# Hybrid diffusion trunk: LRU input weights loaded two channels ahead, slots in order of release, modulation groups spread, another order of the gelu projections

### What is the reference?

```python
for l in range(DEPTH):                       # 2 layers, D_MODEL 1024
    mod = silu(cond) @ w_mod + b_mod         # 6 * 1024: shift, scale, gate for both sub-layers
    h = rmsnorm(x, norm1_g) * (1 + sc1) + sh1
    zx, zg, zf, zc, zs, zgate = split(h @ w_in)
    xc = dwconv1d(zx, lru_conv_w, 4 taps)    # branch A: bidirectional RG-LRU, 8 channel blocks of 128
    r, i = sigmoid(block_diag(xc, wa) + ba), sigmoid(block_diag(xc, wx) + bx)
    log_a = -8 * r * softplus(-lam); a = exp(log_a)
    u = sqrt(1 - exp(2 * log_a)) * (i * xc)
    h_dir = associative_scan(a, u)           # forward and backward
    y_a = (gelu(zg) * (h_f + h_b)) @ lru_out
    y_b = real(fft2(zf, 4 groups of 128)) @ fourier_out
    y_c = silu(layernorm(dwconv1d(za * sigmoid(zb), 31 taps))) @ conf_out
    y_d = (bs * dwconv1d(cs * xs, 3 taps)) @ sc_out
    x = x + g1 * (sum(sigmoid(zgate) * [y_a, y_b, y_c, y_d]) @ w_o)
    h2 = rmsnorm(x, norm2_g) * (1 + sc2) + sh2
    uf = dwconv(h2 @ ffn_up); ff_a, ff_v = split(uf)
    x = x + g2 * ((gelu(ff_a) * ff_v) @ ffn_down)
y = rmsnorm(x, final_g)
```

### Which lines change?

Four things change. (1) `lru_weights` is split: the slice of w_in for channel c + 2 is asked for at the beginning of GpSimd's round c, the gate weights of channel c + 1 where they were. (2) The slots of `ws` go by order of release: the n-th tile takes the slot of the tile that is released as the (n - 4)th. A first pass over the program counts the order. (3) Modulation groups 4 to 9 stand one by one between the Fourier groups, 10 and 11 behind the second Fourier step; the load queue follows. (4) The gelu projections run in the order `ZG_ORDER`, with block 2 of both column groups last, in both layers; the squares, column sums and roots of the norm in front of them in layer 0 move with it. The arithmetic stays.

```diff
--- before.py
+++ after.py
@@ -41,8 +41,8 @@
 
 
 
-    def __init__(self, nc, ctx, known):
-        self.nc, self.ctx, self.known = nc, ctx, known
+    def __init__(self, nc, ctx, known, slots):
+        self.nc, self.ctx, self.known, self.slots = nc, ctx, known, slots
         self.sems, self.count, self.now = {}, {}, {}
 
     def sem(self, name):
@@ -88,6 +88,37 @@
 
         i = self.m.look(("turn", self.name) + key, 0) - self.size
         return None if i < 0 else self.m.known[("freed", self.name) + self.m.known[("whose", self.name, i)]]
+
+
+class Slots(Ring):
+
+
+    def free(self, mark, *key):
+        super().free(mark, *key)
+        self.m.now[("order", self.name, key)] = len([k for k in self.m.now if k[:2] == ("order", self.name)])
+
+    def slot(self, *key):
+        return self.m.slots.get((self.name,) + key, 0)
+
+    def take(self, *key):
+        super().take(*key)
+        return self.slot(*key)
+
+    def before(self, *key):
+        whose = self.m.slots.get(("from", self.name) + key)
+        return self.m.look(("freed", self.name) + whose, None) if whose else None
+
+
+def share_out(now, name, size):
+
+    slots = {}
+    freed = sorted((n, k[2]) for k, n in now.items() if k[:2] == ("order", name))
+    taken = sorted((n, k[2:]) for k, n in now.items() if k[:2] == ("turn", name))
+    for n, key in taken:
+        whose = None if n < size else freed[n - size][1]
+        slots[("from", name) + key] = whose
+        slots[(name,) + key] = n if whose is None else slots[(name,) + whose]
+    return slots
 
 
 class Waits:
@@ -106,6 +137,7 @@
 
 
 BLOCKS = (0, 1, 2)
+ZG_ORDER = ((2, 0), (2, 1), (3, 0), (3, 1), (2, 2), (3, 2))
 CONF_GROUPS = [(0, 9), (9, 9), (18, 9), (27, 4)]
 FFN_TAPS = [(kr, kc) for kr in range(3) for kc in range(3)]
 UNITS = ("F", "B", "P")
@@ -160,13 +192,15 @@
     for g in range(5):
         if g < 4:
             out += [("zf", g, b, 8) for b in BLOCKS]
+        if l == 0:
+            out += [("mod", m, 0, 4) for m in ((4 + g,) if g < 4 else (8, 9))]
         if g:
             out.append(("st2p", g - 1, 0, 4))
         if g < 4:
             out += [("st1", g, b, 2) for b in BLOCKS]
+    out += [("st2", g, hh, 16) for hh in range(2) for g in range(4)]
     if l == 0:
-        out += [("mod", g, 0, 3) for g in range(4, 12)]
-    out += [("st2", g, hh, 16) for hh in range(2) for g in range(4)]
+        out += [("mod", m, 0, 4) for m in (10, 11)]
     out += [("zb", c, b, 8) for c in range(4) for b in BLOCKS]
     out += [("za", c, b, 8) for c in range(4) for b in BLOCKS]
     return out
@@ -197,11 +231,11 @@
 
 
 def build_nc():
-    counted = program(None)[1]
-    return program(counted)[0]
-
-
-def program(known):
+    slots = share_out(program(None, {})[1], "ws", 4)
+    return program(program(None, slots)[1], slots)[0]
+
+
+def program(known, slots):
     nc = bass.Bass("TRN2", target_bir_lowering=False)
 
     def din(name, shape):
@@ -236,7 +270,7 @@
         def sb(name, shape, dt):
             return ctx.enter_context(nc.sbuf_tensor(name, list(shape), dt))
 
-        M = Marks(nc, ctx, known)
+        M = Marks(nc, ctx, known, slots)
         hT = sb("hT", [128, 8, 1536], BF16)
         X = sb("X", [128, 12288], F32)
         AM = sb("AM", [128, 44800], BF16)
@@ -308,7 +342,7 @@
 
         PL4 = Ring(M, "psl", 4)
         PF4 = Ring(M, "psf", 4)
-        WS = Ring(M, "ws", 4)
+        WS = Slots(M, "ws", 4)
         WX = Ring(M, "wx", 2)
         BD = Ring(M, "bd", 2)
         DG = Ring(M, "dg", 2)
@@ -370,11 +404,14 @@
             for g_ in (2, 3, 4):
                 q_std((l_, "in", g_), w_in[l_], g_ * 512)
             if l_ == 0:
-                for g_ in range(4, 12):
+                for g_ in range(4, 10):
                     q_std(("mod", 0, g_), w_mod[0], g_ * 512)
             for hh_ in range(2):
                 q_std((l_, "dftc", hh_), dftc_d, hh_ * 512)
                 q_std((l_, "dfts", hh_), dfts_d, hh_ * 512)
+            if l_ == 0:
+                for g_ in (10, 11):
+                    q_std(("mod", 0, g_), w_mod[0], g_ * 512)
             for g_ in (6, 5):
                 q_std((l_, "in", g_), w_in[l_], g_ * 512)
             for hh_ in range(2):
@@ -463,17 +500,18 @@
                                          rhs=rhs[lo:hi], start=first and i_ == 0, stop=last and i_ == n - 1)
                 return i
 
-            def gelu_zg(l, g):
-                ws = weights(l, "in", g)
-                for b in BLOCKS:
+            def gelu_zg(l):
+                for g, b in ZG_ORDER:
+                    ws = weights(l, "in", g)
                     for jj in range(4):
                         c = 4 * (g - 2) + jj
                         proj(ps[:, take_f("zg", l, c, b), :], ws, jj, l, 1, b).then_inc(*M.up("zg_ps", l, c, b))
-                        if g == 2 and b == 0 and jj == 0 and l:
+                        if (g, b, jj) == (2, 0, 0) and l:
                             ones(l, 1, 2, range(4, 8))
-                    if g == 2 and b < 2 and l == 0:
-                        ones(0, 1, b + 1, range(8))
-                WS.free(("zg_ps", l, c, b), l, "in", g)
+                    if (g, b) == (2, 0) and l == 0:
+                        ones(0, 1, 2, range(8))
+                    if b == 2:
+                        WS.free(("zg_ps", l, c, b), l, "in", g)
 
             def zx(l, c):
                 s = WX.slot(l, c)
@@ -733,10 +771,10 @@
             ones(0, 1, 0, range(8))
             for g in range(4):
                 mod_group(0, g)
+            ones(0, 1, 1, range(8))
             for l in range(DEPTH):
-                gelu_zg(l, 2)
+                gelu_zg(l)
                 zx(l, 0)
-                gelu_zg(l, 3)
                 lru_conv(l, 0)
                 zx(l, 1)
                 for c in range(8):
@@ -1011,22 +1049,18 @@
                              func=AF.Silu).then_inc(*M.up("scond", ci))
             squares(0, 1, 0, range(8))
             root(0, 1, 0)
+            squares(0, 1, 1, range(8))
             scaled(0, 1, 0)
-            squares(0, 1, 1, range(8))
-            gelu_zg(0, 2, 0)
             root(0, 1, 1)
             scaled(0, 1, 1)
             squares(0, 1, 2, range(8))
+            gelu_zg(0, 2, 0)
+            root(0, 1, 2)
             gelu_zg(0, 2, 1)
-            root(0, 1, 2)
             scaled(0, 1, 2)
-            gelu_zg(0, 2, 2)
             for l in range(DEPTH):
-                for b in BLOCKS:
-                    if l:
-                        gelu_zg(l, 2, b)
-                for b in BLOCKS:
-                    gelu_zg(l, 3, b)
+                for g, b in ZG_ORDER[0 if l else 2:]:
+                    gelu_zg(l, g, b)
                 if l:
                     for b in BLOCKS:
                         w.wait_ge(("keep%d" % b,))
@@ -1464,11 +1498,13 @@
                         for o, i in pairs(wsl[s]):
                             h.dma_start(out=o, in_=i).then_inc(*M.up("ws%d" % s, *name, by=16))
 
-            def lru_weights(l, c):
+            def lru_inputs(l, c):
                 s = WX.take(l, c)
                 w.wait_ge(WX.before(l, c))
                 h.dma_start(out=wxs[s], in_=kview(w_in[l])[:, :, 128 * c:128 * c + 128]
                             ).then_inc(*M.up("wx%d" % s, l, c, by=16))
+
+            def lru_gates(l, c):
                 s = BD.take(l, c)
                 w.wait_ge(BD.before(l, c))
                 h.dma_start(out=bds[s][:, 0:2, :], in_=lru_wa[l, :, c].rearrange("d i j -> i d j")
@@ -1527,17 +1563,21 @@
                     h.dma_start(out=cs128[:, :], in_=cs128_d).then_inc(*M.up("cs128", by=16))
                     h.dma_start(out=d256[:, :, :], in_=dft256_d.rearrange("(t p) n -> p t n", p=128)
                                 ).then_inc(*M.up("d256", by=16))
-                    lru_weights(0, 0)
+                    lru_inputs(0, 0)
+                    lru_gates(0, 0)
                     load(4)
                 lru_diag(l, 0)
                 w.wait_ge(("hT", l, 1, 7, 2))
                 zero(borders(lru_pad, 2, 1)).then_inc(*M.up("lru_padz", l))
-                lru_weights(l, 1)
+                lru_inputs(l, 1)
+                lru_gates(l, 1)
                 load(2)
                 lru_diag(l, 1)
                 for c in range(8):
+                    if c < 6:
+                        lru_inputs(l, c + 2)
                     if 0 < c < 7:
-                        lru_weights(l, c + 1)
+                        lru_gates(l, c + 1)
                         lru_diag(l, c + 1)
                     for s in range(5):
                         released(l, SHARES[l][c, s])
@@ -1569,7 +1609,8 @@
                 if l == 0:
                     load()
                     w.wait_ge(("ffact", l, 21, 2))
-                    lru_weights(1, 0)
+                    lru_inputs(1, 0)
+                    lru_gates(1, 0)
                 load(6)
```

### What did one profiled run look like?

How to read it: one execution, slowest core, us unless ns; L and a number is a source line. 1 busy time by engine, 2 the same in 40 slices (tenths; PEclk the granted TensorE clock), 3 DMA queues, 4 the chain that set the end, 5 groups by cost and what they waited for, 6 DMA issues and landing times.

```text
span 2670.5 us, 49644 instructions; the slowest of 8 cores (2645.5 to 2670.5 us)
## 1 busy us (share of the span) xinstructions
PE 2223.5 (83%) x20101; PEld 1009.6 (38%) x20360; DVE 1131.9 (42%) x1488; ACT 958.5 (36%) x1388; POOL 227.1 (9%) x327
## 2 busy tenths in 40 slices
PE   1784565899999988898898767589999998999897
PEld 0232222334444444444443323233444444444443
DVE  2245366511845642222132677541184563222215
ACT  2565356223332432222124656622332243222211
POOL 1010101000000111110001110100000010101000
PEclk7887687999999999998999878799999999999999
DMA  9423822222263244444435222222226314222222
GB/s 201 65 28 38 117 38 38 33 34 48 33 147 59 32 74 77 75 65 65 62 95 101 28 28 38 38 33 33 48 32 155 52 32 65 34 34 43 36 28 95
DMA packets 162927, 158.56 MB, mean 59 GB/s; under 512 B 27920, under 2 KB 144016, under 8 KB 162704
## 3 DMA queue, kind: packets, MB, share of 16 engines
q0 software_dynamic: 146480, 123.05, 31.4%
q1 hardware_dynamic: 16224, 32.31, 3.6%
HBM read 265.79 MB, written 12.62 MB: 104 GB/s over the span
## 4 chain that ended last, share of the span: by engine, by line
PE 72%; issue 8%; DVE 6%; DMA 6%; ACT 6%; POOL 1%; DVEq 0%; ACTq 0%; SPq 0%; POOLq 0%
PE ps L449 42%; PE ps L701 9%; PE ps L462 7%; PE ps L587 7%; DMA AM<-w_in 3%; PE ps L640 2%; DMA ws<-w_in 2%; PE ps L492 1%; PE ps L508 1%; PE ps L442 1%; DMA ws<-w_mod 1%; DVE AM L1233 1%; DMA X<-xP 1%; PE ps L550 1%; ACT X L861 1%
## 5 line engine op out<-in xcount | busy, mean ns | idle before, releaser
L449 PE MATMUL ps<-hT,ws 128*128 128x512 bf16 x5043 | 1197.6, 389 | 109.9 <-issue 21.4
L449 PEld LDWEIGHTS ps<-hT,ws 128*128 128x128 bf16 x5184 | 506.7, 100 | 755.5 <-issue 204.3
L907 ACT ACTIVATE AM<-ps,dpl 128x512 f32<-128x512 f32 x192 | 131.8, 687 | 485.8 <-PE ps L449 467.9
L701 PE MATMUL ps<-AM,ws 128*128 128x512 bf16 x1034 | 231.6, 383 | 3.7 <-ACT AM L980 2.7
L587 PE MATMUL ps<-AM,ws 128*128 128x512 bf16 x902 | 227.0, 379 | 8.1 <-issue 7.6
L1297 DVE CAST AM<-ps 128x512 bf16<-128x512 f32 x132 | 91.3, 693 | 283.9 <-PE ps L449 283.9
L449 PE MATMUL ps<-hT,AM 128*128 128x512 bf16 x373 | 103.6, 439 | 89.8 <-DMA AM<-w_in 79.5
L462 PE MATMUL ps<-AM,dg 32*32 32x512 bf16 x7680 | 137.1, 394 | 44.9 <-issue 35.0
L980 ACT ACTIVATE AM<-ps,ppt 128x512 f32<-128x512 f32 x132 | 83.6, 684 | 249.6 <-PE ps L462 249.6
L1306 DVE SCALAR_TENSOR_TENSOR AM<-ps,ppt,AM 128x512 bf16<-128x512 f32 x132 | 93.0, 747 | 186.9 <-ACT AM L980 186.9
L970 ACT ACTIVATE AM<-ps 128x512 bf16<-128x512 f32 x132 | 79.0, 600 | 237.1 <-PE ps L449 237.1
(11 more groups left out here) (123 smaller groups left out, 2083.7 us busy)
## 6 DMA issues: line engine op xcount, KB each, us to landing
ws<-w_in POOLq DMA_DIRECT2D x32, 1024.0 KB, 11.9
ws<-w_mod POOLq DMA_DIRECT2D x24, 1024.0 KB, 14.3
ws<-ffn_up POOLq DMA_DIRECT2D x22, 1024.0 KB, 9.4
X<-xS SPq DMA_DIRECT2D x4, 2048.0 KB, 21.0
ws<-ffn_down POOLq DMA_DIRECT2D x8, 1024.0 KB, 9.5
xkeep<-X SPq DMA_DIRECT2D x3, 2048.0 KB, 7.4
X<-xkeep SPq DMA_DIRECT2D x3, 2048.0 KB, 20.1
X<-xP SPq DMA_DIRECT2D x2, 2048.0 KB, 17.1
```

Of the source, the lines that this page charges most:

```text
L449: i = h.matmul(out, lhsT=ws[:, k, jj * 128:(jj + 1) * 128], rhs=hT[:, k, cols(b)], start=k == 0, stop=k == 7)
L701: i = h.matmul(ps[:, i_, :], lhsT=lhs, rhs=ffact[:, k, cols(b)], start=k == 0, stop=k == 21)
L907: h.activation(out=tgs[s], in_=ps[:, bankF("g", l, br, m, b), :], func=AF.Tanh, bias=dcol(l, "hbg", br * 8 + m, 1), scale=0.5).then_inc(*M ...
```

### How long did it take before?

| | before |
|---|---|
| median of 3 runs | 2672.5 us (2665.88 to 2898.74) |
| profiled execution | 2672.0 us, span of its slowest core 2670.5 us |
| PE busy | 2223.5 us (83%) |
| DVE / ACT / POOL busy | 1131.9 / 958.5 / 227.1 us |
| chain of waits that ended last | PE 72%, issue 8%, DVE 6%, DMA 6%, ACT 6%, POOL 1% |
| layer 0: first gelu projection, first channel's convolution | at 68.6 us, at 144.2 us |

### What happened to the run time?

New time over old: 0.9551, so faster.

| | before | after |
|---|---|---|
| median | 2672.5 us (5 runs) | 2550.98 us (5 runs, from 2541.91) |
| ratio | | 0.9551, 95% interval 0.9527 to 0.9574 |
| span of the slowest core in the profile | 2670.5 us (core 0) | 2540.3 us (core 5; core 0: 2538.4 us) |

What follows compares the result with a forecast made beforehand. TensorE's work was taken to bound the kernel nearly everywhere, except waits for weights in the LRU stages. 79.5 + 12 + 20 + 10 = about 120 us, less 30 to 35, gains 85 to 90: 2585 us, range 2545 to 2622.

Steps and rivals of the forecast that it cites:

- Slices asked for earlier: Both LRU stages: asking for the w_in slices one channel (30 to 45 us) earlier removes 79.5 us in 6 waits.
- Low clock behind a wait: LRU stages: slice projections take 7.42 us after a wait, 5.34 without; some 2 us each, about 12 us in all.
- Spread modulation groups: Layer 0, eight modulation groups and Fourier matrices: spreading frees most of waits of 9.08 and 12.30 us, about 20 us.
- Refilled waits: 30 to 35 us taken off: short waits on the ScalarE and VectorE per-channel chain grow, and zb's weights wait.
- The first part: LRU channels in less time push VectorE and ScalarE towards their limit; short waits on the per-channel chain grow.
- The second part: Groups 10 and 11 take the first Fourier pair's slots, so zb's weights wait for the second; up to 10 us exposed.
- the deduction: 30 to 35 us taken off the 120 us for growing per-channel chain waits and the later weights of zb.
- The start: Gelu projections wait 7.4 us twice for hT; block 2 last and squares pulled forward give about 10 us back.
- the items of the LRU stages: Slice waits 79.5 us, low clock behind them about 12 us, spread modulation groups about 20 us.
- the 120 us before the deduction: Sum of what can go: 79.5 (slice waits) + 12 (clock) + 20 (modulation groups) + 10 (start) us.

### Why the prediction held its range, and where its sum was off

The forecast was 2585 us, in a range of 2545 to 2622; the kernel took 2551.0 us, where the kernel before took 2672.5 (ratio 0.9551). The main cause of the 121.5 us is that TensorE no longer waits for weights in the two LRU stages: 72 us in layer 0 (358.5 to 286.2 us, medians of six cores) and 13.5 us in layer 1 (304.9 to 291.4). In an LRU stage TensorE works through eight channels, and each needs its own slice of w_in. On core 0 the waits for weight loads there were 80.3 and 24.1 us, and after the change there are none. Asking for the slices two channels ahead, alone, shortened these stages by 41.5 and 12.3 us; putting the spread modulation groups back in one row cost 29.8 us of it. The rest is the start, the stretch of the gelu projections (21 us), and layer 0's up projections, which the prediction did not look at (14 us).

- **Slices asked for earlier.** The prediction said that 79.5 us of waits go. They went: a load that had been asked for in the round that uses it is now asked for a round earlier, and no wait for a slice is left. By itself this gave 54 us by the medians and 59 by the ratio, because TensorE then ran sooner into the modulation and Fourier loads (those waits grew from 24.9 to 32.0 us in layer 0) and into the per-channel chain.
- **Low clock behind a wait.** The prediction put this at about 12 us. The projection of a slice took 7.42 us behind a wait, at a granted clock of 0.71 of 2.4 GHz, and 5.34 us without one, at 1.00. The six projections behind a wait took 6.71 to 8.19 us, 12.5 us more in all than six at 5.34. After the change the granted clock of layer 0's LRU stage rose from 0.78 to 0.86, TensorE's recorded busy time falling from 221.4 to 213.5 us on core 0; in layer 1 from 211.0 to 207.3. That is 11.6 us, which also holds the slow matmuls behind the waits for modulation and Fourier tiles, so the size is right only roughly. The Trainium skill, "TensorE: Matmul & The Clock Gate", section "HAM oscillation — how this bites in real kernels", describes the same course: DMA waits between groups of matmuls let the clock fall, and the next group starts slow. This trace agrees, with 7.42 us at 0.71 beside 5.34 us at 1.00.
- **Spread modulation groups.** The prediction put spreading them at about 20 us, which was too small: with them in one row again the changed kernel's stage took 316.0 us instead of 286.2, 30 us. It counted the longest wait for a modulation tile and for a Fourier tile (9.08 and 12.30 us), and not that the waits for modulation tiles grow when the slices before them come on time.
- **Refilled waits.** The prediction took 30 to 35 us off: ScalarE and VectorE would fill a part of the gaps again, and up to 10 us would come back because groups 10 and 11 take the slots that the weights of zb (a projection of the conformer branch) had. The first part is real: idle time ended by ScalarE, VectorE and issue grew by 11 us in layer 0 (61.3 to 72.4) and 13 us in layer 1 (69.9 to 83.3), 24.5 us on core 0, against the 20 to 25 us that were left for it. The second part did not occur: no DMA wait is left in that stage. So the deduction was too large by some 5 to 10 us.
- **The start.** The prediction expected about 10 us from the gelu projections; it was 21 us (77.3 to 56.2), and 20.8 with the new order alone. Two waits of 7.4 us became one of 2.0: on core 0 TensorE's idle time in the stretch fell from 16.9 to 3.2 us. Its recorded busy time fell from 58.7 to 52.9 us: 1.9 us of this is a batch of eight column sums that now runs ahead of the stretch, in the wait for the first weights, and the clock rose from 0.84 to 0.92. The prediction counted part of the waits and left out the low clock behind them, though it had counted that in the LRU stage, and the moved batch.
- **The step that was missing: slots in order of release.** The prediction gave this part no term. It shortened layer 0's up projections from 340.4 to 325.8 us by itself (326.0 in the changed kernel). There the ring whose slots are taken strictly in turn lets GpSimd issue two 2 MB reads back to back once a round, because the up tile stands in the queue ahead of the modulation tile, whose slot has long been free. With the strict ring kept and only these two swapped in the queue, so that they are issued some 12 us apart, the stage took 326.4 us. So it is the spacing of the loads, not the release order as such. No semaphore wait on a weight tile stands in that stage, before or after; what went is idle time that no semaphore ends (27.7 to 19.2 us, median of six cores) and low clock (on core 0 0.95 to 0.98, with the recorded busy time down from 302.0 to 294.0 us).

The sum: the items of the LRU stages were put at about 111 us, less 30 to 35, so about 79; measured 86 (medians of six cores). The start was put at 10; measured 21. The up stage was put at 0; measured 14. These are 7 + 11 + 14 = 32 us of the 34 us between 2585 and 2551. The time lay inside the range, near its lower end, for these three reasons. That the 120 us before the deduction come so near to the saving is luck: the sum had no term for the up stage and half of one for the start, and the refilling took 24.5 us on core 0.

Why loads issued together lengthen the gaps can be followed a step further in the traces. The Trainium skill, "Runtime: NRT & Kernel Launch", section "Instruction fetch mechanics", says that each sequencer streams its program through a DMA queue of its own in blocks of 16 KiB, and that crossing from one block to the next is mostly hidden. The queue of instructions in the up stage before (core 1) agrees in size: 0.66 MB in 40 packets, 16.5 KB each, for 10,211 matmuls and weight loads on TensorE, beside the weight loads' queue:
```profile
q0 software_dynamic: 26038, 23.81, 45.2%
q8 instruction: 40, 0.66, 0.8%
```
The crossing is not hidden here. The trace shows idle times like this one, in the middle of the eight matmuls of one projection tile, 10 us behind a pair of loads issued at 954.89 and 955.75 us (core 1, before):
```profile
961.18 0.60 PE L449 MATMUL ps<-hT,ws 128*128 128x512 bf16 x2
965.03 4.88 PE L449 MATMUL ps<-hT,ws 128*128 128x512 bf16 x14 [3.24 <-issue]
```
What the queues moved in that gap (core 1, 961.79 to 965.03 us) is weights and one block of instructions, which moved from 962.61 to 963.52 us:
```profile
q0 software_dynamic: 657, 0.66, 122.8%
q8 instruction: 1, 0.02, 1.8%
```
This holds for every such gap. On cores 0 to 5 of the two kernels and the six other runs the up stages have 434 idle gaps of over 1 us ended by "issue", and each of them ends 1.19 to 1.65 us after an instruction packet has ended; the times that lie so far behind a packet are only 5 to 6% of the stage. So by the timing, what TensorE waits for in these gaps is its next block of instructions.

Spacing the loads changed how many of these blocks came beside weights. Before there are 58 gaps with a mean of 2.66 us, and the block of every one came while weight packets were moving, though they move in 41% of the time only. With slots in order of release, with the two loads swapped and in the changed kernel it is 30 gaps of 52, 55 and 48, with means of 2.1 to 2.6 us; the other gaps have means of 1.5 to 1.8 us. At the place of the gap above the clock follows too: behind the gap of 3.24 us the granted clock was 0.65 (965.03 to 969.91 us), and behind the gap at the same place with the loads swapped, 2.60 us long, it stayed at 1.00.

What stays open is where the block loses the time. The packet itself takes 1.0 us on average in every one of these kernels, so the delay lies ahead of its start, but the trace does not show when a block is asked for; that it queues behind the weights is an argument. Reading seven eighths less of each modulation tile shortened the stage by 10 us (to 330.3 us, cores between 323.6 and 339.1), which speaks for the loads as the cause too.

### What carries over to other kernels?

A small weight slice that is asked for in the round in which it is used, behind loads that wait for slots in the same queue, cost waits of 6 to 19 us each here; ask for it one round earlier, ahead of those loads. Count the low clock behind each wait with the wait, and when one load's wait goes, look which load stands next in line. Read every stage for what a new slot order does to the times at which loads are issued, also where TensorE waits for no load: idle time ended by "issue" in the middle of a group of matmuls can be a wait for a block of the program, which the packets of the instruction queue show.

### What did the hardware show that was not expected?

In a stage whose matmuls wait for no weight tile, the moments at which weight loads are issued moved the time by 14 us of 340: the same bytes issued as back-to-back pairs or about 12 us apart made the difference between 340.4 and 326.4 us. TensorE ran out of instructions there: with 10,211 matmuls and weight loads in 338 us (core 1), it stood still about ten times for 2.7 us on average until a 16 KB block of its program had come, and behind one of 3.24 us the granted clock was 0.65. Eight of them a core are left after the change, 18 us in all.
